# A one-core transformer block: x loaded second, b_exp1 split later, q and k copies ahead of rounding, pooling products inside attention's last steps, the gated sum turned in halves

## The diff under test

1. x is loaded after the first chunk of w_ada, not after the second.
2. b_exp1 is loaded ahead of chunk 9 instead of after chunk 5, into the space of qkT instead of that of v; POOL's splitting of it moves with the load.
3. In blocks 5 and 6 of w_in, ACT copies the turned q and k before it rounds the next quarter, instead of after.
4. The last gate quarter comes in attention step 15 instead of after the last step, and two of the four products with w_proj_b come in steps 16 and 17.
5. The gated sum mg is turned in two halves: the first is turned, and four of the eight products of the first output tile with w_out are taken, before PE waits for the second. mT holds the blocks in another order for that.

```diff
-        b1raw = v[:, :, :].rearrange("p a b -> p (a b)")[0:PARTS * E, :]
+        b1raw = qkT[:, 0:2 * FF // T, :].rearrange("p a b -> p (a b)")[0:PARTS * E, :]
...
-            for n in range(2):
-                load(n)
+            load(0)
             sp.dma_start(pos_i[:, :], A["positions"].rearrange("a (t p) -> (a p) t", p=P),
                          allow_slow_non_contiguous=True).then_inc(pos_loaded, 16)
             for tt in range(NT):
                 sp.dma_start(x[:, tt, :], A["x"][0, tt * P:(tt + 1) * P, :]).then_inc(x_loaded, 16)
-            for n in range(2, 6):
+            for n in range(1, 6):
                 load(n)
-            for part in range(PARTS):
-                sp.dma_start(b1raw[part * E:(part + 1) * E, :], A["b_exp1"][0]).then_inc(b1_loaded, 16)
...
             for n in range(7, NPRE):
+                if n == 9:
+                    for part in range(PARTS):
+                        sp.dma_start(b1raw[part * E:(part + 1) * E, :], A["b_exp1"][0]).then_inc(b1_loaded, 16)
...
+            def pool_product(i):
+
+                half, tt = i // NT, i % NT
+                n = CHUNKS.index(("pb", 0))
+                wait_chunk(n)
+                pe.wait_ge(scores_copied, UNITS - 1 + i // NT)
+                product(bank(i), lambda g: yT[:, g, tt * P:(tt + 1) * P],
+                        lambda g: chunk(n, NG)[:, g, half * COLS:(half + 1) * COLS], NG).then_inc(proj_b_done, 1)
...
                     scores(i)
-                if i < UNITS - 1:
+                if i < UNITS:
                     late_quarter(i)
+                else:
+                    pool_product(i - UNITS)
                 if 1 <= i <= UNITS:
                     turn_probs(i - 1)
                 if i >= 2:
                     values(i - 2)
 
-            late_quarter(UNITS - 1)
-
-            n = CHUNKS.index(("pb", 0))
-            wait_chunk(n)
-            for i in range(2 * NT):
-                half, tt = i // NT, i % NT
-                product(bank(i), lambda g: yT[:, g, tt * P:(tt + 1) * P],
-                        lambda g: chunk(n, NG)[:, g, half * COLS:(half + 1) * COLS], NG).then_inc(proj_b_done, 1)
+            for i in range(2, 2 * NT):
+                pool_product(i)
...
-            for j in range(4):
+            for j in range(2):
+                pe.wait_ge(mg_ready, NT)
+                turn(mg, m_turned, j, 4 + j)
+
+            def out_product(i, ks):
+                tt, half = i // 2, i % 2
+                m = CHUNKS.index(("out", half))
+                wait_chunk(m)
+                for k in ks:
+                    last = nc.tensor.matmul(bank(i), mT[:, (k + KH) % KD, tt * P:(tt + 1) * P], chunk(m)[:, k, :],
+                                            start=(k == 0), stop=(k == KD - 1))
+                return last
+
+            pe.wait_ge(mT_ready, 2)
+            out_product(0, range(KH))
+            for j in range(2, 4):
                 pe.wait_ge(mg_ready, 2 * NT)
                 turn(mg, m_turned, j, 4 + j)
             pe.wait_ge(mT_ready, 4)
-            for i in range(2 * NT):
-                tt, half = i // 2, i % 2
-                m = CHUNKS.index(("out", half))
-                wait_chunk(m)
-                product(bank(i), lambda k: mT[:, k, tt * P:(tt + 1) * P], lambda k: chunk(m)[:, k, :],
-                        KD).then_inc(out_done, 1)
+            out_product(0, range(KH, KD)).then_inc(out_done, 1)
+            for i in range(1, 2 * NT):
+                out_product(i, range(KD)).then_inc(out_done, 1)
...
             for b in range(Z_EARLY):
                 for q in range(QUARTERS * b + Q_RING, QUARTERS * (b + 1) + Q_RING):
-                    rounded_quarter(q)
                     if b >= Z_EARLY - 2:
                         j = (b - Z_EARLY + 2) * QUARTERS + q - QUARTERS * b - Q_RING
                         act.wait_ge(qk_turned, j + 1)
                         copy(qkT[:, 2 * j:2 * j + 2, :], bank(4 + j % 2)[:, :]).then_inc(qkT_ready, 1)
+                    rounded_quarter(q)
                 act.wait_ge(quarter_done, QUARTERS * (b + 1))
-                if b == 4:
+                if b == Z_EARLY - 3:
                     act.wait_ge(b1_ready, 1)
...
-                nc.scalar.activation(mT[:, 2 * j:2 * j + 2, :], bank(4 + j)[:, :], ACT.Copy, scale=0.5
+                at = (2 * j + KH) % KD
+                nc.scalar.activation(mT[:, at:at + 2, :], bank(4 + j)[:, :], ACT.Copy, scale=0.5
                                      ).then_inc(mT_ready, 1)
```

## The computation

```python
mod = silu(c) @ w_ada + b_ada                      # 1024 -> 6 * 1024: shifts, scales, gates
h = rmsnorm(x, g_pre_mix) * (1 + sc1) + sh1
z = h @ w_in                                       # 1024 -> 3*1024 (q, k, v) + 512 (u) + 2*1024 (gates)
q, k = partial_rope(q), partial_rope(k)
o = rmsnorm(diff_attention(q, k, v, lam), g_subln) * 0.8     # 8 heads, causal
y_a = o @ w_proj_a
y_b = (multiscale_pool(u) per group @ w_pool * pool_scale) @ w_proj_b
mixed = (sigmoid(gate_a) * y_a + sigmoid(gate_b) * y_b) @ w_out
x = x + gt1 * rmsnorm(mixed, g_post_mix)
h = rmsnorm(x, g_pre_ffn) * (1 + sc2) + sh2
f = moe(h)            # top 4 of 32 experts: clamped SwiGLU of h @ w_exp1[e] + b_exp1[e], then @ w_exp2[e] + b_exp2[e]
x = x + gt2 * rmsnorm(f, g_post_ffn)
```

## Baseline

| | |
|---|---|
| median of 3 runs | 1410.21 us (1405.48 to 1411.35) |
| profiled execution: own time / span | 1402.83 us / 1401.0 us |
| PE busy | 1245.0 us, 89% |
| DVE busy | 379.7 us, 27% |
| ACT busy | 306.2 us, 22% |
| POOL busy | 30.2 us, 2% |
| DMA | 470.40 MB, 336 GB/s over the span |
| mean granted TensorE clock | 0.976 |

### One profiled run, no edit

One profiled execution on the slowest core, in us unless ns is written; L12 is line 12 of the kernel. 1 busy time (PEld: TensorE's weight loads), 2 busy tenths in 40 slices (PEclk: granted clock), 3 DMA queues, 4 the chain that ended last, 5 costly groups with the idle time before them and its releaser, 6 DMA issues.

```text
span 1401.0 us, 20201 instructions
## 1 busy us (share of the span) xinstructions
PE 1245.0 (89%) x7507; PEld 539.9 (39%) x7508; DVE 379.7 (27%) x904; ACT 306.2 (22%) x644; POOL 30.2 (2%) x20
## 2 busy tenths in 40 slices
PE   4898898986999988888899999999888888888996
PEld 2675566643333322322234334343232232223342
DVE  2853277537211211111121111211111111112113
ACT  1443365313112111111111212111111111111111
POOL 0610000000000000000000000000000000000000
PEclk9899998997999999999999999999999999999998
DMA  9977745343299999999979975999999999999794
GB/s 339 328 275 264 289 160 178 123 183 121 66 411 410 410 409 410 410 410 410 410 300 410 410 298 217 377 410 410 410 409 410 410 410 410 410 410 410 294 410 192
DMA packets 137872, 470.40 MB, mean 336 GB/s; under 512 B 8973, under 2 KB 9562, under 8 KB 137626
## 3 DMA queue, kind: packets, MB, share of 16 engines
q1 hardware_dynamic: 137322, 468.41, 86.0%
q10 hardware_dynamic: 528, 1.70, 0.3%
HBM read 469.04 MB, written 1.05 MB: 336 GB/s over the span
## 4 chain that ended last, share of the span: by engine, by line
PE 45%; DMA 24%; SPq 22%; DVE 5%; issue 2%; ACT 2%; DVEq 0%; ACTq 0%
PE ps L820 25%; DMA ring<-in_w_exp_dram 21%; SPq L473 21%; DMA ring<-in_w_in_dram 2%; PE pss L569 2%; PE pss L851 2%; PE pss L600 2%; PE ps L812 2%; PE pss L601 2%; PE pss L602 2%; DVE p_lo L1244 1%; PE ps L600 1%; PE ps L602 1%; PE ps L601 1%; PE ps L577 1%
## 5 line engine op out<-in xcount | busy, mean ns | idle before, releaser
L820 PE MATMUL ps<-ring,xe 128*64 128x512 f32 x2368 | 546.5, 598 | 53.0 <-DMA ring<-in_w_exp_dram 50.6
L820 PEld LDWEIGHTS ps<-ring,xe 128*64 128x64 f32 x2368 | 157.0, 136 | 382.6 <-issue 229.4
L820 PE MATMUL ps<-ring,aT 128*64 128x512 f32 x1184 | 274.5, 599 | 26.0 <-DMA ring<-in_w_exp_dram 25.5
L1569 DVE TENSOR_SCALAR zg<-ps 128x256 f32<-128x256 f32 x74 | 31.4, 425 | 514.5 <-PE ps L820 514.5
L820 PEld LDWEIGHTS ps<-ring,aT 128*64 128x64 f32 x1184 | 79.6, 136 | 187.7 <-issue 143.8
L1125 ACT ACTIVATE sg<-zg 128x256 f32<-128x256 f32 x74 | 30.9, 417 | 409.5 <-DVE zg L1569 409.5
L1588 DVE SCALAR_TENSOR_TENSOR ye_lo<-ps,wslot,ye_hi 128x512 fp32r<-128x512 f32 x37 | 27.8, 750 | 319.7 <-ACT ye_hi L1146 319.7
L1244 DVE TENSOR_TENSOR p_lo<-ring,p_hi 128x1024 fp32r<-128x1024 f32 x52 | 80.3, 1556 | 49.0 <-ACT p_hi L944 48.8
L944 ACT ACTIVATE aT<-ps 128x256 f32<-128x256 f32 x74 | 28.4, 384 | 282.0 <-PE ps L842 282.0
L944 ACT ACTIVATE p_hi<-ring 128x1024 fp32r<-128x1024 f32 x52 | 54.7, 1059 | 83.6 <-PE pss L602 42.9
L600 PE MATMUL pss<-p_hi,hT_hi 128*128 128x512 f32 x144 | 60.2, 418 | 9.4 <-DVE p_lo L1244 9.4
(11 more groups left out here) (228 smaller groups left out, 909.2 us busy)
## 6 DMA issues: line engine op xcount, KB each, us to landing
ring<-in_w_exp_dram SPq DMA_DIRECT2D x384, 1024.0 KB, 18.2
ring<-in_w_ada_dram SPq DMA_DIRECT2D x12, 2048.0 KB, 9.8
ring<-in_w_in_dram SPq DMA_DIRECT2D x11, 2048.0 KB, 11.4
ring<-in_w_proj_a_dram SPq DMA_DIRECT2D x2, 2048.0 KB, 8.2
ring<-in_w_out_dram SPq DMA_DIRECT2D x2, 2048.0 KB, 7.8
ring<-in_w_proj_b_dram SPq DMA_DIRECT2D x1, 2048.0 KB, 7.4
x<-in_x_dram SPq DMA_DIRECT2D x2, 512.0 KB, 11.0
gt<-in_b_ada_dram SPq DMA_DIRECT2D x2, 512.0 KB, 14.3
```

Source lines behind the costliest of these rows:

```text
L820: last = nc.tensor.matmul(bank(b)[tile * SLOTS:(tile + 1) * SLOTS, :], lhs, rhs[:, cols + tile * COLS:cols + (tile + 1) * COLS], start=sta ...
```

## A guess before measuring

The prediction took the first 350 us as a line of dependent stages on PE, with short holes, ahead of an untouched expert stage. Its terms summed to 22 us, from 1410.2 to 1388 us, range 1380 to 1399.

## Timing with the edit

The edit saved 0.86% of the run time.

| | before | after |
|---|---|---|
| median | 1410.64 us (1405.48 to 1411.35) | 1396.51 us (1394.28 to 1396.61) |
| ratio | | 0.9914, 95% interval 0.9892 to 0.9936 |
| profiled execution: own time / span | 1402.83 / 1401.0 us | 1396.6 / 1394.7 us |
| POOL busy | 30.2 us | 27.4 us |
| mean granted TensorE clock | 0.976 | 0.975 |

What follows compares the result with a forecast made beforehand.

Steps and rivals of the forecast that it cites:

- the step that failed: Blocks of w_in: moving b_exp1's split to blocks with w_ada products, where DVE has more slack, gains 1 us.
- the way to a slower kernel of about 1416 us: Chunk stages: POOL still slows DVE's subtractions, ACT stops for b_exp1; chances 0.05 within 0.5%, 0.01 slower by over 0.5%.
- x second: Start: x lands about a chunk earlier, so PE can turn it near 23 us instead of 26.8; 4 us.
- Copies first: Blocks 5 and 6: the first qkT hole closes, the next chunk's slot frees earlier; 7 of 9.3 us.
- Attention's end: End of attention: the last gate quarter and half the pooling products fill PE's holes, PE keeps its clock; 8 us.
- Halves: Wait for mg's second half: four products move into its 3.0 us, but a second copy wait appears; 2 us.
- What is won before it should reach the end: Expert stage: untouched and starts when PE gets there, so all 22 us gained ahead should reach the end.

## Review

### Why the prediction was right in its range and missed one of its steps

The forecast was 1388 us, 22 us below the time before, within 1380 to 1399. The kernel took 1396.5 us: faster, by 14 us. The main cause of the outcome is that the sum of the other parts is worth about 22 us and that moving b_exp1's split takes about 10 us of it back: with b_exp1 alone put back the kernel took 1386.5 us (before: 1409.1), and with POOL's splitting left out of the changed kernel (in what follows: with no split) 1385.5 us.

**b_exp1: the step that failed.** I gave the move a gain of 1 us, as the blocks that it moves to also hold w_ada products, "where DVE has more slack". It costs about 10 us. POOL's subtractions and casts (4.1 to 5.0 and 2.8 us each) stretch each p_lo, DVE's subtraction for a quarter of a chunk, from 1.23 us to about 3.8 us. The Trainium skill says in "SBUF — State Buffer", Terms, that DVE and GpSimd arbitrate for one read and write port pair, taken exclusively for a whole instruction, so that the loser blocks. By that rule a subtraction waits out POOL's instruction, and the trace agrees: three subtractions took 11.4 us while POOL's four instructions ran.

What this costs depends on the place. With the split in its old place, the w_ada product after block 2 began 4.7 us later than with no split (80.9 against 76.2 us; I had bounded this at 3.4 us from PE's waits for p_lo), yet only 1.6 us of this was left at the products of b_exp2: with no split PE stood 4.3 us ahead of the pooling, for a copy that ACT makes behind the next chunk, and with the split only 1.3 us. In blocks 3 and 4 the split delays the subtraction that frees the space for block 5's chunk. It ended at 105.8 us, against 102.2 with b_exp1 put back and 97.5 with no split; the load began right behind it each time, and block 5 began at 116.2, 112.6 and 107.9 us. Against the run with b_exp1 put back, the loss of 1.6 us at the w_ada products after block 4 became 5.6 us at the pooling, where PE then stood 5.6 us, and 7.8 us at the scores, as the pooling behind that hole took 5.9 us at a granted clock of 0.63 (3.7 us at 1.00 with b_exp1 put back). I had weighed the slack of DVE in the blocks themselves and not what their last subtraction releases. The mechanism stood in the prediction only as the way to a slower kernel of about 1416 us. Its first half came true, at 10 us; ACT did not stop for b_exp1's parts, which were ready at 102.3 us, ahead of its next work at 113.6 us.

**The other four parts.** With b_exp1 alone put back, the products of b_exp2 began 22.0 us earlier than in the first trace of the kernel before, where I had counted 21. Of this, 2.0 us stood at the w_ada product after block 2 (3.5 against the second trace); 8.6 us came from the w_ada products after block 4 to the first scores, 8.6 us from there to w_proj_a, and 2.8 us behind it. I had counted 4, 7, 8 and 2 us: the first was too large and the second too small, and that the sum came out within 1 us is partly luck.

**x second.** I counted 4 us, as x's turning could begin near 23 us. It began at 24.4, and x left the chain; but PE then waited for the fourth chunk of w_ada, which landed at 31.6 us. Block 0 began 0.6 us earlier in one trace and 3.0 in the other. Most of the difference is the clock: the last w_ada product took 3.44 us in the one and 1.92 in the other. The term was too large because all four chunks must land in any order. It was not run alone.

**Copies first.** I counted 7 us. In the changed kernel, putting ACT's copies back behind the rounding cost 3.3 us at the entry to the experts and nothing in the time (1395.6 against 1396.5 us). The two holes of 5.0 and 4.2 us closed, as said; but a hole of 5.6 us stood before the pooling, for ACT's last copies behind a chunk that came late. With b_exp1 put back that hole was 1.3 us, and the stretch from the w_ada products after block 4 to the scores took 51.0 us, against 59.6 in the kernel before and 57.2 in the changed one. So most of this part's gain was lost to the move of b_exp1, and its price of 3.3 us holds only beside that move.

**Attention's end.** I counted 8 us, and the stretch from the first scores to w_proj_a was 7.7 us shorter than with this part alone put back; in the two pairs of traces of before and after it shrank by 8.7 and 8.6 us. In the time, putting it back costs 3.4 us.

**Halves.** I counted 2 us; from w_proj_a's first quarter to the products of b_exp2 the traces show 2.5 and 2.3 us. It was not run alone.

**What reaches the end.** "What is won before it should reach the end" held but for one item. In both traces of the changed kernel PE runs at half the clock into the experts' first item: from the products of b_exp2 to ye_hi, the first item's weighted output, it takes 31.4 and 31.6 us, which costs 4.2 and 4.4 us against the kernel before (27.2). With attention's end or the copies put back, that stretch took 27.8 and 27.3 us, so single parts show less in the time than in the trace. With b_exp1 put back it took 27.2 us, and there the clock adds to the part: 8.0 us at the products of b_exp2 became 12.2 at ye_hi. With no split it took 31.4 us, and 9.6 us at the products of b_exp2 were 9.7 at ye_hi; so the 11 us of that run are the overlap's price without a change of clock. What decides between the two is open: the length of the half clock does not follow the entry time (27.2 us at an entry of 325.4 us, 31.4 at 323.8 and 333.3, 27.3 at 336.7), and nothing was run that sets it.

### What to carry to other kernels

Work of GpSimd that overlapped two-operand VectorE work lengthened it threefold here (1.23 to 3.8 us); place such work by what the last of the lengthened instructions releases, not by how busy VectorE is. Where that instruction frees the space of the next load, the delay was passed on whole and grew (6.4 us after block 4, 9.6 us at the experts, between the changed kernel and the one with no split); where PE later waits for a load anyway, part of it was absorbed (4.7 us became 1.6). Parts are not independent: the stretch that holds the copies shrank by 8.6 us beside one placing of b_exp1 and by 2.4 beside the other. And a part's price read from the trace should be followed past the next stretch at low clock before it is added to a sum.

### What the runs showed of the hardware

The granted clock can stay at its lower level while PE is fully busy. In the changed kernel's table of stretches (us, then busy times, granted clock, DMA share, GB/s):

```profile
335.00:340.00 5.00, 5.00 (x14) 1.27 (x12) 0.00 (x0) 1.10 (x2) 0.00 (x0) 0.50 0.02 5
```

and in its second trace the 10 us from 330 on:

```profile
330.00:340.00 10.00, 10.00 (x59) 4.45 (x58) 1.24 (x8) 2.08 (x3) 0.00 (x0) 0.50 0.01 2
```

PE is busy throughout and is granted 1.2 of 2.4 GHz. With b_exp1 put back, after the same sequence of work, it is at full clock from 325 us on:

```profile
325.00:335.00 10.00, 10.00 (x60) 3.75 (x59) 0.48 (x5) 2.08 (x3) 0.00 (x0) 1.00 0.01 2
```

PE had stood 8.1 us for h2 in each of these runs, before 318.6 us in the changed kernel (317.2 in its second trace) and before 310.9 us with b_exp1 back.
